# Two rows of each batch scaled by ScalarE and added by GpSimd, then summed by TensorE as one row

### Which function is being tuned?

```python
def expert_block(args):
    hb, ib, gb = args
    u = u_tab[ib]
    act = jax.nn.gelu(jnp.einsum('td,ted->te', hb, u))
    return jnp.einsum('te,ted->td', gb * act, v_tab[ib])
```

### Which lines change?

In the first 23 batches of tiles 0 and 1 (`ADDED[n]` is 1), ScalarE multiplies the v halves of rows 0 and 1 in place by their coefficients. GpSimd adds row 1 to row 0, in its own queue at the place where it would issue the gather into row 0's slot. TensorE then multiplies row 0 by the identity matrix, after the rows of the batch that still use a diagonal. Row 0's slot is free once TensorE has done the whole batch, row 1's once GpSimd has added it. VectorE's rows stay as they were.

```diff
--- before.py
+++ after.py
@@ -59,6 +59,7 @@
 BY_DVE += [0 if b < 1 else 1 if b < 9 else 2 if b < FOLD_AT else 0 for b in range(NBATCH)]
 BY_DVE += [0] * (2 * NBATCH)
 PAIR_AT = NORM_AT + 1
+ADDED = [1 if b < FOLD_AT else 0 for b in range(NBATCH)] * 2 + [0] * (2 * NBATCH)
 
 
 def row_places():
@@ -225,6 +226,8 @@
         coef_ready = sem("coef_ready")
         diag_ready = sem("diag_ready")
         acc_done = sem("acc_done")
+        scaled = sem("scaled")
+        added = sem("added")
         v_done = sem("v_done")
         py_copied = sem("py_copied")
         rs3_ready = sem("rs3_ready")
@@ -261,7 +264,19 @@
 
         def by_pe_before(n):
 
-            return BATCH * n - by_dve_before(n)
+            return BATCH * n - by_dve_before(n) - added_before(n)
+
+        def added_before(n):
+
+            return sum(ADDED[:n])
+
+        def diag_rows(n):
+
+            return range(2 * ADDED[n], BATCH - by_dve(n))
+
+        def diags_before(n):
+
+            return sum(len(diag_rows(m)) for m in range(n))
 
         def row_of(r):
 
@@ -532,6 +547,12 @@
             nc.gpsimd.iota(iota16[:], pattern=[[1, TOPK]], base=0, channel_multiplier=0,
                            allow_small_or_imprecise_dtypes=True).then_inc(s_masks, 1)
 
+            def add_rows(n):
+
+                pool.wait_ge(scaled, added_before(n) + 1)
+                into, other = (row_of(BATCH * n + s)[:, D:2 * D] for s in (0, 1))
+                nc.gpsimd.tensor_tensor(into, into, other, ALU.add).then_inc(added, 1)
+
             def gather(j, h, k):
 
                 at = TOPK * h + k
@@ -540,8 +561,13 @@
                     pool.wait_ge(om_mm, 4)
                 elif held is not None:
                     n, s = held // BATCH, held % BATCH
-                    if s < BATCH - by_dve(n):
-                        pool.wait_ge(v_done, by_pe_before(n) + s + 1)
+                    if ADDED[n] and s == 0:
+                        add_rows(n)
+                        pool.wait_ge(v_done, by_pe_before(n + 1))
+                    elif ADDED[n] and s == 1:
+                        pool.wait_ge(added, added_before(n) + 1)
+                    elif s < BATCH - by_dve(n):
+                        pool.wait_ge(v_done, by_pe_before(n) + s - 2 * ADDED[n] + 1)
                     else:
                         pool.wait_ge(acc_done, by_dve_before(n) + s - (BATCH - by_dve(n)) + 1)
                 nc.gpsimd.indirect_dma_start(
@@ -742,9 +768,14 @@
                 eng.wait_ge(arg_ready, n + 1)
                 activation(g_exp[:, u, :], g_arg[:, u, :], ACT.Exp, scale=-GELU_B).then_inc(gexp_ready, 1)
                 eng.wait_ge(coef_ready, n + 1)
+                if ADDED[n]:
+                    for s in range(2):
+                        row = row_of(BATCH * n + s)[:, D:2 * D]
+                        ins = activation(row, row, ACT.Copy, scale=coef[:, u, s:s + 1])
+                    ins.then_inc(scaled, 1)
                 if n >= 2:
                     eng.wait_ge(v_done, by_pe_before(n - 1))
-                for s in range(BATCH - by_dve(n)):
+                for s in diag_rows(n):
                     activation(diag[:, BATCH * u + s, :], ident[:], ACT.Copy,
                                scale=coef[:, u, s:s + 1]).then_inc(diag_ready, 1)
 
@@ -1273,14 +1304,19 @@
             def batch(j, b, u):
 
                 n = NBATCH * j + b
-                for s in range(BATCH - by_dve(n)):
-                    eng.wait_ge(diag_ready, by_pe_before(n) + s + 1)
-                    row = row_of(BATCH * n + s)
-                    for half in range(2):
-                        ins = mm(py[:, 512 * half:512 * half + 512], diag[:, BATCH * u + s, :],
-                                 row[:, D + 512 * half:D + 512 * half + 512],
-                                 start=False, stop=False, skip_group_check=True)
-                    ins.then_inc(v_done, 1)
+                for i, s in enumerate(diag_rows(n)):
+                    eng.wait_ge(diag_ready, diags_before(n) + i + 1)
+                    sum_row(diag[:, BATCH * u + s, :], row_of(BATCH * n + s))
+                if ADDED[n]:
+                    eng.wait_ge(added, added_before(n) + 1)
+                    sum_row(ident[:], row_of(BATCH * n))
+
+            def sum_row(by, row):
+
+                for half in range(2):
+                    ins = mm(py[:, 512 * half:512 * half + 512], by, row[:, D + 512 * half:D + 512 * half + 512],
+                             start=False, stop=False, skip_group_check=True)
+                ins.then_inc(v_done, 1)
 
             eng.wait_ge(s_masks, 1)
             eng.wait_ge(s_fill, 2)
```

### What does the profiler show before the change?

The page is one execution under the profiler, slowest core; times in us unless marked ns, Lnnn a source line. Parts: engine busy times, 40 slices in busy tenths (PEclk is TensorE's granted clock), DMA queues, the critical chain, the costliest instruction groups (busy, mean ns, idle before and its releaser), DMA issues.

```text
span 1708.8 us, 17676 instructions
## 1 busy us (share of the span) xinstructions
PE 1516.0 (89%) x5988; PEld 928.7 (54%) x5988; DVE 1197.8 (70%) x3408; ACT 344.1 (20%) x988; POOL 635.7 (37%) x520
## 2 busy tenths in 40 slices
PE   8898898999998999999989998989997777777777
PEld 7887465655754566667767554545453333333233
DVE  0302776877665777888788776877778777777774
ACT  1312111221111334332211211111121111111111
POOL 0000333333333333443433344545555445445440
PEclk9999999999999999999999999999999999999998
DMA  8456999878999999999999999999999999999994
GB/s 300 170 197 259 386 415 368 343 289 332 412 421 420 421 372 356 399 377 363 421 421 420 414 410 421 421 421 420 421 422 422 421 417 420 422 419 412 417 411 178
DMA packets 91594, 647.16 MB, mean 379 GB/s; under 512 B 10224, under 2 KB 12272, under 8 KB 13552
## 3 DMA queue, kind: packets, MB, share of 16 engines
q0 software_dynamic: 73728, 536.90, 76.8%
q1 hardware_dynamic: 15584, 103.37, 15.7%
q10 hardware_dynamic: 2192, 5.77, 0.9%
HBM read 643.90 MB, written 2.10 MB: 378 GB/s over the span
## 4 chain that ended last, share of the span: by engine, by line
PE 57%; DMA 26%; DVE 9%; POOL 3%; issue 2%; ACT 2%; POOLq 0%; DVEq 0%; ACTq 0%
DMA rows<-table,idx 23%; PE py L1280 22%; PE pf L1067 8%; PE px L1244 4%; DVE rows L967 3%; DMA front<-table,idx 3%; PE pf L1135 3%; PE pf L1185 3%; POOL rows L547 3%; PE pf L1060 2%; PE pf L1097 2%; PE pf L1080 2%; PE px L1215 2%; PE px L1111 2%; PE pf L1146 1%
## 5 line engine op out<-in xcount | busy, mean ns | idle before, releaser
L547 POOL DMA_INDIRECT rows<-table,idx x440 | 543.4, 1235 | 952.0 <-PE py L1280 644.2
L1280 PE MATMUL py<-rows,diag 128*128 128x512 f32 x1460 | 696.5, 630 | 131.0 <-ACT diag L565 130.8
L1280 PEld LDWEIGHTS py<-rows,diag 128*128 128x128 f32 x1460 | 286.4, 201 | 500.2 <-issue 325.3
L967 DVE CUSTOM_DVE_ANT_0 rows<-rows,h 128x1024 f32<-128x1024 f32 x348 | 411.0, 1222 | 85.3 <-DMA rows<-table,idx 84.3
L565 ACT ACTIVATE g_exp<-g_arg 128x4 f32<-128x4 f32 x128 | 26.2, 205 | 885.3 <-DVE g_arg L976 885.3
L1280 PE MATMUL py<-front,diag 128*128 128x512 f32 x288 | 136.2, 623 | 27.7 <-ACT diag L565 27.7
L565 ACT ACTIVATE diag<-ident,coef 128x128 f32<-128x128 f32 x437 | 141.7, 391 | 82.8 <-DVE coef L980 82.2
L1067 PE MATMUL pf<-front,wring 128*128 128x144 f32 (+1 forms) x640 | 146.9, 388 | 2.5 <-DVE front L796 2.5
L967 DVE CUSTOM_DVE_ANT_0 rows<-rows,front 128x1024 f32<-128x1024 f32 x92 | 110.2, 1223 | 40.6 <-DMA rows<-table,idx 40.3
L1067 PEld LDWEIGHTS pf<-front,wring 128*128 128x128 f32 x640 | 99.9, 190 | 44.6 <-issue 3.5
L547 POOL DMA_INDIRECT front<-table,idx x72 | 91.2, 1267 | 85.8 <-PE py L1280 51.1
(11 more groups left out here) (162 smaller groups left out, 1501.7 us busy)
## 6 DMA issues: line engine op xcount, KB each, us to landing
wring<-weights SPq DMA_DIRECT2D x96, 1024.0 KB, 8.9
rows<-table,idx POOLq DMA_INDIRECT x440, 16.2
x<-x ACTq DMA_DIRECT2D x4, 512.0 KB, 7.6
front<-xT ACTq DMA_DIRECT2D x1, 1536.0 KB, 7.4
front<-table,idx POOLq DMA_INDIRECT x72, 20.9
sk_sb<-sk SPq DMA_DIRECT2D x1, 1024.0 KB, 19.2
out<-x ACTq DMA_DIRECT2D x2, 512.0 KB, 5.6
out<-h ACTq DMA_DIRECT2D x2, 512.0 KB, 7.8
```

The lines of the kernel that those rows point to most:

```text
L547: nc.gpsimd.indirect_dma_start(out=row_of(SEL * j + at), out_offset=None, in_=table, in_offset=bass.IndirectOffsetOnAxis(ap=idx[:, j % 2, ...
L967: ins = dve.tensor_tensor_reduce(out=row[:, 0:D], in0=row[:, 0:D], in1=h2_of(j), scale=1.0, scalar=0.0, op0=ALU.mult, op1=ALU.add, accum_o ...
L1280: ins = mm(py[:, 512 * half:512 * half + 512], diag[:, BATCH * u + s, :], row[:, D + 512 * half:D + 512 * half + 512], start=False, stop=F ...
```

### How fast was the old version?

| | before |
|---|---|
| median of three | 1709.63 us |
| profiled execution's own time | 1710.55 us |
| its span | 1708.8 us |
| TensorE matmul busy | 1516.0 us (89%) |
| VectorE busy | 1197.8 us (70%) |
| ScalarE busy | 344.1 us (20%) |
| GpSimd busy | 635.7 us (37%) |
| mean DMA rate | 379 GB/s |
| chain of waits | TensorE 57%, DMA 26%, VectorE 9%, GpSimd 3% |

### Did it help?

The edit cost 0.67% of the run time.

The changed kernel took 1720.23 us (median of four, 1719.19 to 1723.05) against 1709.88 us for the kernel before on the same chip: ratio 1.0067, 95% interval 1.0052 to 1.0082. It is 10 to 12 us slower. The profiled execution has a span of 1718.9 us against 1708.8 us.

A forecast was written before the change was run, and what follows sets the result against it. The prediction took DMA to bound the saturated stretches and TensorE the others between about 190 and 820 us. Waits of 28 us less 15 us won made 13 us slower: 1722 us, range 1685 to 1760.

The forecast's parts named there:

- Little of the saved TensorE time comes back: Tiles 0 and 1 before batch 23: of 83 us saved, 54 us lie where DMA isn't saturated; 15 us won.
- 362 GB/s as room: At 650 to 700 us DMA moves only 362 GB/s with TensorE busy, so time can be won or lost.
- A sum on GpSimd takes 2.3 us and a scaling on ScalarE 1.0 us: Added operations per changed batch, 1024 columns each: GpSimd's sum 2.3 us, one ScalarE scaling 1.0 us, two rows 2.1 us.
- Some 12 batches in which TensorE waits lose 2.3 us each: Batches where coef comes just in time: path to the row sum 6.2 instead of 3.9 us, 28 us lost.
- my own 1.8 us: TensorE's matmul time for one row of four, from twelve matmuls in 5.42 us.
- the old path: Coef to row sum before, two rows on VectorE: 0.4 us of diagonal and 3.5 us of matmuls, 3.9 us.
- ScalarE's attention work comes 1.5 us later: In changed batches, ScalarE's attention work behind the scaling comes about 1.5 us later; no term in the sum.
- The later release of the slots: The first row's ring slot comes free some 4 us later; ring about neutral in the saturated stretches.
- The 15 us given back: Unsaturated batches outside the 12: 1.8 us saved each, but TensorE mostly waits after coef; 15 us won in all.

The follow-up runs named there:

- the short sum: The changed kernel with GpSimd adding only the first 128 of 1024 columns, the rest of row 1 left out: 1708.82 us, ratio 0.9994.

### Why was the prediction right in its outcome and wrong in its account?

I forecast 1722 us, slower; the kernel took 1720.23 us against 1709.88 us, ratio 1.0067 (1.0052 to 1.0082). The main cause is that the two engines that take over the row stand in series with work that the next batch waits for. Most of it shows in the attention of tile 1, where ScalarE's scalings make the way from one batch's coefficients to the next's 12.6 us long, and TensorE's lap had been 11.2 us. With ScalarE's scaling and GpSimd's sum both cut to 128 of 1024 columns the kernel took 1694.24 us, 0.9905 of before: the saved TensorE time is worth about 16 us, and the two operations cost about 26 us (1720.2 less 1694.2).

- *Little of the saved TensorE time comes back: of 83 us, 54 us lie where the DMA isn't saturated, and 15 us of them are won.* The size was right: about 16 us came out as time once nearly nothing else was in the way. The reasons are right in part. At 450 to 500 us the DMA moves 421 GB/s before and 420 after. But at 650 to 700 us of the kernel before I read 362 GB/s as room, while the DMA engines were busy for 0.95 of the time. And in that stretch, where the attention of the last two tiles runs, something else leaves no room: with both operations cut short the way from one batch's coefficients to the next's through ScalarE and VectorE takes 11.1 us, where TensorE's own lap had taken 11.2 us or a little more.
- *A sum on GpSimd takes 2.3 us and a scaling on ScalarE 1.0 us.* Nearly right: 2.46 and 1.14 us. The Trainium skill, "GPSIMD Engine Reference" (3.1 Elementwise — side-by-side cycle accounting), gives about 2.6 cycles per element for a two-input operation on GpSimd; with its clock of 1.2 GHz that is an estimate of 2.2 us for 1024 columns. The measured mean is 0.2 us above it.
- *Some 12 batches in which TensorE waits lose 2.3 us each, 28 us in all, by a path from the coefficients to the row sum of 6.2 instead of 3.9 us.* This is the step that failed. Such waits exist: TensorE waits 66 us for the sum in all, most of it in tile 0. But with TensorE not waiting for the sum the kernel took 1714.68 us, so the wait costs 5.5 us of the whole time and not 28. In tile 0 it cost 7.8 us, hidden by what the saved row gained there, and tile 0 came out level. From batch 1 to batch 9 of tile 1, where most of the loss is, it cost nothing. One batch of tile 0, batch 7, shows that 2.3 us was too much as well. Two rows at my own 1.8 us are 3.6 us and not the 3.5 I added, which makes the old path 4.0 us; and there the old path was longer than I had it. TensorE had stood idle for 4.5 us, and while it worked on the two rows the granted clock was 0.53, in round terms 1.2 and not 2.4 GHz. They took 6.66 us; the batch before, at full clock, had taken 3.60 us. The one row that is left now takes 3.78 us at a clock of 0.50. From the coefficients to the end of the row sum it was 7.2 us before and is 8.7 us after, 1.5 us more and not 2.3. These are the timelines of TensorE (start us, us, engine, line), before and then after:

```profile
297.17 6.66 PE L1280 MATMUL py<-rows,diag 128*128 128x512 f32 x8 [4.51 <-ACT diag L565]
```

```profile
296.47 3.78 PE L1317 MATMUL py<-rows,ident 128*128 128x512 f32 x4 [10.57 <-POOL rows L554]
```

- *ScalarE's attention work comes 1.5 us later.* I named this and left it out of the sum without a reason, and it makes most of the loss in the stretch where the time went. The first attention activation now starts 2.5 us behind the coefficients, 0.9 us before. In batches 1 to 9 of tile 1 ScalarE's scalings come ahead of the attention's activations; VectorE's next dot products wait for these. The loop through ScalarE and VectorE takes 12.6 us a batch, TensorE's own had taken 11.2 us. The stretch from the coefficients of batch 1 to those of batch 9 grew from 95.2 to 104.2 us; with the scalings alone cut to 128 columns it is 96.8 us, with the sum alone cut 101.4 us, and with TensorE not waiting for the sum still 104.2 us. In the kernel before, holding ScalarE's attention work back by 1.3 us more per batch (2.2 instead of 0.9 us behind the coefficients) stretched it by itself to 98.3 us, and the whole time was 1.0020 of before (1.0007 to 1.0033). Leaving the change out of these nine batches took the kernel to 1.0023 of before.
- *Not foreseen: VectorE is held while GpSimd adds.* VectorE's busy time rose by 48 us with not one instruction more. `cand`, an instruction with two SBUF inputs, took 0.41 us before and up to 2.58 us after, and it ends 0.3 us behind GpSimd's sum. FIND_INDEX8, with one SBUF input, passes at its usual 0.28 us. The Trainium skill, "SBUF — State Buffer" (SBUF: two separate sides), says that GpSimd and VectorE share a pair of ports that one of them holds for a whole instruction, and that VectorE needs it in a two-port mode, or with two SBUF inputs against a GpSimd operation that reads SBUF; for `cand` and FIND_INDEX8 the trace agrees. In the attention stretch the laps that go through a held `cand` take 12.85 us, with the short sum 12.3 us. What the hold cost in the whole time is not settled: the short sum takes away the hold and TensorE's wait together, 11.4 us in all, and of the 12.3 us that it gave back in tile 0 the wait made up 7.8 us.
- *The later release of the slots is about neutral in the saturated stretches.* The rate bears it out, 421 GB/s before and 420 GB/s after at 450 to 500 us; no run tests it alone.

That the total came so near is luck. The 15 us given back were about right, and against them stood 28 us for TensorE's wait, which cost 5.5 us; ScalarE's later attention work and VectorE being held, which I hadn't priced, made up the difference. The lower granted clock of TensorE, 0.939 over the whole run where it was 0.958, is part of these costs, and no run parts it from the waits that go with it.

### What carries over to other kernels?

Before work is moved from the busiest engine to an idle one, look at what stands behind it in the idle engine's queue: ScalarE was busy 20% of the time, and 1.6 us more per batch, ahead of activations that the next batch needed, made a loop of 12.6 us out of one that had fitted inside 11.2 us. Work the loops out one by one (TensorE's own, ScalarE with VectorE) from the chain's rows: the second-longest becomes the limit soon after the first is relieved, as here at 11.1 us behind 11.2. When two costs lie on different laps or paths, each hides part of the other, and an experiment on each alone understates both: without the long scalings 6 us came back, without the long sum 11 us, without both 26 us.

### What did the runs show of the hardware?

- While GpSimd's two-input sum runs, `cand`, an instruction of VectorE with two SBUF inputs, doesn't end before it, and some small ones with one input are held too: `cab`, of 16 columns, went from 0.17 to a mean of 1.09 us. MAX8, FIND_INDEX8 and MATCH_REPLACE8 were not slowed. Means over 14 instructions of `cand`: 0.41 us before, 1.39 us with the change, 0.46 us with GpSimd's sum cut to 128 columns. From the groups of VectorE in the changed kernel:

```profile
L948 DVE TENSOR_TENSOR cand<-tops 128x256 f32<-128x256 f32 x14 | 19.4, 1386 | 0.0
...
L969 DVE TENSOR_SCALAR cab<-ci 128x16 uint32<-128x16 uint32 x14 | 15.3, 1092 | 0.0
...
L947 DVE FIND_INDEX8 topi<-tops,hit 128x8 uint32<-128x128 f32 x28 | 7.6, 285 | 0.0
```

- A copy in place of 1024 columns on ScalarE took 1.04 us with a constant scale and 1.14 us with a scale read per partition. The Trainium skill, "ScalarE: Activation LUTs" (What ACT_TABLE_LOAD costs), puts a per-partition operand at about 93 ns; the trace agrees.
- TensorE runs at a lower clock behind its pauses. At 450 to 500 us it was busy for 40.64 us at a granted clock of 0.90 after, where it was busy throughout at 1.00 before. In batch 7 of tile 0 its first matmuls behind a pause ran at about half speed, with the change (a pause of 10.6 us, clock 0.50) and without it (4.5 us, clock 0.53).
